# GpSimd norms the token rows in eight operations at the start of the routing, instead of VectorE between the pairs of item 0

**Trace summary.** One profiled execution on the slowest core, in us unless ns is written; L12 is line 12 of the kernel. 1 busy time (PEld: TensorE's weight loads), 2 busy tenths in 40 slices (PEclk: granted clock), 3 DMA queues, 4 the chain that ended last, 5 costly groups with the idle time before them and its releaser, 6 DMA issues.

```text
span 1570.5 us, 20695 instructions
## 1 busy us (share of the span) xinstructions
PE 1555.6 (99%) x7290; PEld 1292.5 (82%) x7290; DVE 1224.9 (78%) x1136; ACT 1058.9 (67%) x1069; POOL 85.9 (5%) x93
## 2 busy tenths in 40 slices
PE   9999999999999999999999999999999999999997
PEld 7888888888888888887888888888888888888885
DVE  6654864554666487998898898898898898898897
ACT  6566554444656657777777777777777777777775
POOL 0000000000000000538000000000000000000200
PEclk9999999999999999999999999999999999999998
DMA  9853455455543354999999999999999999999993
GB/s 363 302 195 130 157 197 191 185 187 187 188 173 127 122 213 177 370 382 384 419 359 381 397 370 379 389 372 378 393 374 369 396 378 371 392 378 371 416 411 124
DMA packets 75505, 472.84 MB, mean 301 GB/s; under 512 B 9232, under 2 KB 15120, under 8 KB 21056
## 3 DMA queue, kind: packets, MB, share of 16 engines
q1 hardware_dynamic: 72800, 462.80, 77.1%
q0 software_dynamic: 2512, 9.12, 1.5%
q10 hardware_dynamic: 144, 0.26, 0.0%
HBM read 459.57 MB, written 12.58 MB: 301 GB/s over the span
## 4 chain that ended last, share of the span: by engine, by line
PE 95%; DMA 2%; SPq 1%; DVE 1%; ACT 1%; POOL 0%; issue 0%; DVEq 0%; ACTq 0%; POOLq 0%
PE bank L543 29%; PE bank L545 29%; PE bank L544 29%; PE bank L899 1%; PE bank L626 1%; PE bank L648 1%; DMA raw_ring<-in_w_dense 1%; PE bank L580 1%; DMA h_rows<-work,row_to 1%; PE bank L636 1%; POOL h_rows L510 0%; DVE w_lo L1434 0%; PE bank L610 0%; DMA raw_ring<-in_w_moe 0%; ACT w_hi L1050 0%
## 5 line engine op out<-in xcount | busy, mean ns | idle before, releaser
L1434 DVE TENSOR_TENSOR w_lo<-raw_ring,w_hi 128x2048 fp32r<-128x2048 f32 x424 | 970.7, 2292 | 198.5 <-ACT w_hi L1050 191.7
L1050 ACT CAST w_hi<-raw_ring 128x2048 fp32r<-128x2048 f32 x425 | 812.9, 1913 | 183.7 <-PE bank L545 175.9
L543 PE MATMUL bank<-w_hi,xg_hi 128*128 128x512 f32 x888 | 351.9, 396 | 1.1 <-DVE w_lo L1434 1.0
L545 PE MATMUL bank<-w_hi,xg_lo 128*128 128x512 f32 x888 | 346.3, 390 | 0.0
L544 PE MATMUL bank<-w_lo,xg_hi 128*128 128x512 f32 x888 | 346.1, 390 | 0.0
L543 PE MATMUL bank<-w_hi,t_hi 128*128 128x512 f32 x672 | 269.4, 401 | 0.9 <-DVE w_lo L1648 0.6
L545 PE MATMUL bank<-w_hi,t_lo 128*128 128x512 f32 x672 | 261.9, 390 | 0.0
L544 PE MATMUL bank<-w_lo,t_hi 128*128 128x512 f32 x672 | 261.9, 390 | 0.0
L543 PE MATMUL bank<-w_hi,aT_hi 128*128 128x512 f32 x536 | 209.7, 391 | 0.0
L545 PE MATMUL bank<-w_hi,aT_lo 128*128 128x512 f32 x536 | 208.6, 389 | 0.0
L544 PE MATMUL bank<-w_lo,aT_hi 128*128 128x512 f32 x536 | 208.6, 389 | 0.0
(11 more groups left out here) (203 smaller groups left out, 876.3 us busy)
## 6 DMA issues: line engine op xcount, KB each, us to landing
raw_ring<-in_w_moe SPq DMA_DIRECT2D x336, 1024.0 KB, 7.4
raw_ring<-in_w_dense SPq DMA_DIRECT2D x89, 1024.0 KB, 4.8
h_rows<-kT SPq DMA_DIRECT2D x22, 256.0 KB, 6.3
gates<-h_rows SPq DMA_DIRECT2D x7, 512.0 KB, 8.5
y_rows<-gates POOLq DMA_DIRECT2D x7, 512.0 KB, 8.6
raw_ring<-in_w_dense SPq DMA_DIRECT2D x8, 256.0 KB, 6.3
raw_ring<-in_w_dense SPq DMA_DIRECT2D x4, 512.0 KB, 9.8
gates<-in_x_T SPq DMA_DIRECT2D x2, 512.0 KB, 5.4
```

Of the source, the lines that this page charges most:

```text
L543: pe.matmul(to, l_hi, r_hi, start=first, stop=False)
L545: return pe.matmul(to, l_lo, r_hi, start=False, stop=last)
L1050: act.copy(w_hi[:, u % SPLIT, :], raw_ring[:, u % RAW, :]).then_inc(s_hi, 1)
L1434: dve.tensor_tensor(w_lo[:, s, :], raw_ring[:, u % RAW, :], w_hi[:, s, :].bitcast(F32), ALU.subtract).then_inc(s_lo, 1)
```

**Timings so far.**

- time, median of 3: 1573.14 us
- profiled execution, its span: 1572.39 us, 1570.5 us
- PE busy: 1555.6 us (99%), granted clock 0.997
- DVE, ACT, POOL busy: 1224.9, 1058.9, 85.9 us
- PE busy of 20 us, at 600, 620, 640, 660, 680: 19.83, 20.00, 20.00, 20.00, 20.00 us
- PE busy of 20 us, at 700, 720, 740: 18.86, 19.05, 20.00 us
- the four VectorE operations of line 1705: 744 to 749 ns each, 650.3 to 689.1 us
- GpSimd's route arithmetic (lines 490 to 504): 639.6 to 664.7 us
- GpSimd TENSOR_TENSOR, 3 of 128x8 (L516), shortest of 128x16: mean 206 ns, 214 ns
- GpSimd TENSOR_SCALAR, 2 of 128x128 (L526): mean 2686 ns

**Task.**

```python
def rms_norm(x, gain):
    return x * lax.rsqrt(jnp.mean(x * x, axis=-1, keepdims=True) + RMS_EPS) * gain

def moe_swiglu(h, w_router, w_gate, w_up, w_down):
    logits = jnp.einsum('btd,de->bte', h, w_router)
    top_val, top_idx = lax.top_k(logits, 2)
    top_w = jax.nn.softmax(top_val, axis=-1)
    combine = jnp.sum(one_hot(top_idx, 8) * top_w[..., None], axis=-2)
    out = jnp.zeros_like(h)
    for e in range(8):
        out = out + combine[..., e:e + 1] * swiglu(h, w_gate[e], w_up[e], w_down[e])
    return out
...
h = rms_norm(x, norm_ffn[layer])
x = x + moe_swiglu(h, ...)
```

**Patch.** The four fused VectorE operations between the pairs of item 0 go. GpSimd does the same arithmetic in eight operations, a multiplication by the per-token factor and one by the gain for each 128 x 512 part, as soon as the factor (s_rstd) and the gain (s_gain) are there, ahead of its wait for the counts (s_over). With nothing between the pairs, VectorE runs pairs 2 to 5 of item 0 in one loop.

```diff
+            pool.wait_ge(s_rstd, 4)
+            pool.wait_ge(s_gain, 16)
+            for t in range(TB):
+                for h in range(2):
+                    a = slice(h * COL, (h + 1) * COL)
+                    link(pool.tensor_scalar(h_tok[:, t, a], xs[:, t, a], rstd[:, t:t + 1], None, ALU.mult))
+                    pool.tensor_tensor(h_tok[:, t, a], h_tok[:, t, a], gain[:, a], ALU.mult).then_inc(s_hnorm, 1)
             pool.wait_ge(s_over, 1)
             link(pool.tensor_tensor(r_shift, r_cum, c_expert, ALU.subtract))
...
-            def normed_rows(t, h):
-
-                if (t, h) == (0, 0):
-                    dve.wait_ge(s_rstd, 4)
-                    dve.wait_ge(s_gain, 16)
-                a = slice(h * COL, (h + 1) * COL)
-                dve.scalar_tensor_tensor(out=h_tok[:, t, a], in0=xs[:, t, a], scalar=rstd[:, t:t + 1], in1=gain[:, a],
-                                         op0=ALU.mult, op1=ALU.mult).then_inc(s_hnorm, 1)
...
                 pair_at(0, 1, sixth=weigh_choices, eighth=count_choices)
-                pair_at(0, 2, sixth=lambda: normed_rows(0, 0))
-                pair_at(0, 3, sixth=lambda: normed_rows(0, 1), eighth=lambda: normed_rows(1, 0))
-                pair_at(0, 4, eighth=lambda: normed_rows(1, 1))
-                pairs_from(0, 5)
+                pairs_from(0, 2)
                 pair_at(0, PAIRS - 1, rows=1)
```

**Effect.** New time over old: 1.0013, so close to no change.

The changed kernel took 1574.38 us (median of 20 runs, 1572.79 to 1576.42) beside 1572.45 us for the kernel before on the same chip (20 runs): a ratio of 1.0013, interval [1.0007, 1.0019]. It is 1.9 us slower. The profiled execution took 1575.18 us, with a span of 1573.3 us.

What follows compares the result with a forecast made beforehand. TensorE was taken to bound the kernel, busy throughout from 620 to 700 us. From 1573.1 us, minus 2.1 for the early scatter and plus 4.5 for the routing stall gave about 1575.6 us, range 1571.0 to 1580.0.

Steps and rivals of the forecast that it cites:

- The time and the side: Whole kernel: 1575.6 us, range 1571.0 to 1580.0; chances 0.10 faster, 0.48 within 0.2%, 0.42 slower.
- plus 4.5 us for the stall: Routing chain to 604.6 us: five to six operations each wait for a GpSimd operation; chain 4 to 5 us late.
- minus 2.1 for the early scatter: Scatter starts near 665 us instead of 691; TensorE's 1.1 and 1.0 us waits for rows and weights go.
- Removing VectorE's four operations gives nothing by itself: 620 to 700 us: the four operations, 3 us in all, were hidden behind busy TensorE and give nothing themselves.
- Each engine shuts the other out: GpSimd and VectorE with two SBUF inputs: each blocks the other for an instruction; GpSimd's small operations take 0.2 or 2.3 us.
- The clock was kept for the far end of the range: TensorE's stall at the routing: a clock that falls there, or GpSimd operations nearer 1.5 us, gives 1578 to 1580 us.

**Why the prediction was right, and which of its steps were not.**

The main cause of the slower time: GpSimd's eight operations read SBUF while VectorE's routing chain, with TensorE waiting for it, also reads two SBUF tensors per operation, and they hold that chain. In the profile the first expert product came 3.86 us later, and the earlier scatter gave 2.5 us back. The same eight operations added to the old kernel, whose rows still came late, cost 3.9 us, 1576.24 against 1572.38; with the eight held until the chain was over, the time fell from 1574.4 to 1571.7 us.

**The time and the side were right.** The forecast was 1575.6 us, in 1571.0 to 1580.0, with 0.48 on a change within 0.2%; it measured 1574.38, a ratio of 1.0013 [1.0007, 1.0019], slower and within 0.2%. Against before at 1572.45 us the forecast of plus 2.4 us met plus 1.9. That they lie this close is in part luck. The forecast's two terms were plus 4.5 us for the stall and minus 2.1 for the early scatter; in the profile they are plus 3.8 (the 3.86 us less what is made up by 642 us) and minus 2.5, which is 1.3 us more. The rest is a loss past 1476 us that the prediction did not have: 1.6 us in the profiled execution, and 0.6 us if all that is left in the median is put down to it.

**Removing VectorE's four operations gives nothing by itself: right.** TensorE was busy without a gap while they ran, and it still is. They are not free in any place: all four in pair 2 of item 0 made TensorE 0.7 us late.

**The early scatter takes away both late waits, minus 2.1 us: right, and a little more than said.** TensorE's 1.14 and 0.95 us of idle time at 700 to 740 us are gone. SyncE's queue had stood 11.6 us at the row load, with the weight fills behind it, and now does not. The same product of TensorE was 3.50 us late ahead of this place and 0.97 us behind it, so 2.5 us came back: the printed waits leave out some 0.16 us of each stall. With no GpSimd work added and VectorE's four operations all in pair 2, the scatter started at 664.7 us, the same waits went, and the kernel took 1570.86 against 1572.38 us, ratio 0.9990 [0.9981, 1.0000], which just reaches no gain.

**Each engine shuts the other out: right in direction, and narrower than said.** A routing operation of 0.17 us took 1.12 us and ended within 0.02 us of the end of GpSimd's. When GpSimd ran memsets at that place, which read nothing, the routing operations took 0.17 us and the time was that of before (1572.70 against 1572.68 us). Reductions, with one input, stayed at 0.17 us even under reading operations; some other one-input operations were held too, as the part on what was left out says. The Trainium skill states the rule for two inputs ("SBUF — State Buffer", section "Who interferes with whom"): VectorE with two SBUF inputs contends with a GpSimd instruction that reads SBUF and not with one that only writes. The runs here agree on both halves, with 1.12 us under reading operations and 0.17 us under memsets.

**The size of the stall: the term that was mis-sized.** The prediction put GpSimd's operation at 0.95 us, let five or six routing operations wait for one each, and came to 4 to 5 us at the ranks. The 0.95 us was drawn out from operations of 8 and 16 columns at 1.5 ns a column. Those on the page before, a mean of 206 ns and a shortest of 214 ns, give 1.0 ns a column, and both lie far from 512 columns. Measured: 1.26 to 1.30 us for the product of two tensors, some 2.1 ns a column over 0.2 us, and 1.56 us for the product by the per-token factor, 11.5 us from the end of the weight subtraction that held the first one to the end of the last. Yet only four routing operations were held, 2.65 us together, and the ranks came 2.5 us late. The operation with one tensor input held its neighbour for part of its time only: one that ran 603.12 to 604.69 us let a two-input operation finish at 603.84 us and the next ones pass at 0.17 us each.

**A part of the cost was left out.** The prediction ended the damage at the ranks. But GpSimd worked on until 611.8 us, and one-input operations of VectorE between ranks and gather were held too (0.89 instead of 0.18 us, 0.93 instead of 0.60), which put the gather another 0.94 us late. The gather and what follows to the first product with gathered tokens then took 0.42 us longer than before. 2.50 + 0.94 + 0.42 is the 3.86 us, beside 4.5 forecast: a stall forecast 2 us too large and 1.36 us behind it left out cancelled for the most part, which is luck too.

**The clock was kept for the far end of the range, and it did fall.** After 2.3 us of standing still, TensorE's granted clock read 0.54 and 0.61 in the two stretches of 2 us from 608 us, near its 1.2 GHz level. In the profiles it cost little: with the eight operations added to the old kernel the stall was the same 2.3 us and the clock stayed at 1.00, the gather began equally late, and the difference until the first product with gathered tokens was 0.57 us. That profile is probably the exception: the mean granted clock of its execution was 0.998, and 0.996 or 0.997 in eight of the ten executions of that kernel, beside 0.998 in 28 of 31 of the old kernel on the same chip. One such fall takes some 0.001 off the mean (an estimate from the two stretches), so the clock most likely fell in those eight too. Why it does not in some is open.

**What stays unsettled.** With only one of the four parts at the start of the routing the stall was 0.7 us, and with all four behind it there was none; the times, 1572.6 and 1571.7 us, are higher than this alone would make them. Their profiles show where it went: GpSimd's held operations then met VectorE's weight subtractions, of which some took up to 3.4 us instead of 2.29, and TensorE fell back 0.6 and 1.3 us by 642 us. The order of the times is that of the stalls; their intervals, about 1.5 us to either side, do not resolve the exact distances. The three profiles of kernels whose GpSimd operations read SBUF at the start of the routing also lost 0.8 to 1.6 us past 1476 us, where VectorE waits for rows gathered back, and the four others, the old kernel's and that of the memsets among them, lost at most 0.2; no link was found, so up to 0.6 us of the measured 1.9 has no shown cause.

**What to carry to other kernels.**

Before giving an idle GpSimd a piece of work, find what VectorE does at that moment and who waits for it: even operations of 0.17 us, when they read two SBUF tensors, took up to 1.16 us, until GpSimd's operation of 1.3 us had ended. The gain here lay in when the rows were ready, not in which engine made them: moving VectorE's own four operations into one earlier pair took 1.5 us off (at the edge of what ten runs resolve), where the change added 1.9. In a queue that serves loads in order, a load that waits for late data delays every fill behind it, so look there for the cause of a stall that names a weight. To price a stall, compare when the same product starts in both kernels on either side of it: a printed wait of 2.34 us made what followed 2.50 us late.

**What the runs showed of the hardware that was not expected.**

- GpSimd's multiplication of 128x512 floats by a per-partition factor took 1.56 us, longer than the 1.26 us of its product of two tensors, but held VectorE for only about the first 0.7 us of it.
- One-input operations of VectorE from SBUF to SBUF were held as well, even by memsets: two of 128x128 took 1.05 us instead of 0.60.
- VectorE's weight subtractions hold GpSimd more than GpSimd holds them: one GpSimd operation took 5.72 us among them instead of 1.56, and the longest of the subtractions 3.38 us instead of 2.29.
- The same stall of 2.3 us brought TensorE's granted clock down to 0.54 in one profile and left it at 1.00 in another; by the mean clocks on record it most likely fell in eight of ten executions of the kernel whose profile shows no fall.
